# Attention scores of layer 1 in three passes of split halves, and the last layer-0 branch split one unit sooner

### What is the reference?

```python
# D_MODEL 2048, SEQ 256, DEPTH 2, 12 attention heads, each with two maps of 64 channels
for i in range(DEPTH):
    h = _rms_norm(x, pre_norm[i])
    proj = h @ w_in[i]                       # 2048 x 7168
    if i % N_MIXERS == 0:
        tok_out = _short_conv_mixer(...)     # layer 0
    else:
        tok_out = _diff_attention_mixer(...) # layer 1
    cross_out = _memory_cross_attention(q_mem, mem_n, w_kv_mem[i])
    branch = jnp.concatenate([tok_out, cross_out], axis=-1) * jax.nn.silu(gate)
    x = x + _rms_norm(branch @ w_out[i], post_norm[i])

# in _diff_attention, all in float32, q and k after rotary:
scores = jnp.einsum('bqhmd,bkhmd->bhmqk', q_blk, k) * scale   # m: the two maps, d = 64
scores = jnp.where(causal, scores, NEG_BIG)
probs = jax.nn.softmax(scores, axis=-1)
weights = probs[:, :, 0] - lam * probs[:, :, 1]
```

### Which lines change?

Queries and keys after rotary are split, in place, into a high half (ScalarE copy to float32r) and a low half (VectorE subtraction), and the scores are the sum of low x high, high x low and high x high, three float32r matmuls for each plain one, still in two row halves. The splits of the queries hang at unit 1 of the gate group, those of the keys after its last unit. Apart from that, the last branch of layer 0 is split at unit 3 of the first output group; before, ScalarE did it at unit 4 and VectorE at unit 5.

```diff
+    def sb_at(name, shape, at, dt=f32r):
+        return nc.alloc_sbuf_tensor_at(name, shape, dt, offset=at).ap()
+    qT_lo, qT_hi, kT_lo, kT_hi = (sb_at(name, [P, 512], xb_at + 4 * 512 * i)
+                                  for i, name in enumerate(("qT_lo", "qT_hi", "kT_lo", "kT_hi")))
...
         def diff_scores(p, first=False):
-            pe.wait_ge(rope_done, p * 2 + 2)
+            pe.wait_ge(q_lo_ready, p + 1)
+            pe.wait_ge(k_lo_ready, p + 1)
             if not first:
                 pe.wait_ge(o_taken, p)
             for h in range(2):
                 for t in range(TT):
-                    for m in range(2):
-                        o, rows = (score0 if t == 0 else score1)[:, m, h, :], slice(DIFF_DIM * m, DIFF_DIM * (m + 1))
-                        last = mm(o, qT[rows, 256 * h + P * t:256 * h + P * (t + 1)],
-                                  kT[rows, 256 * h:256 * h + P * (t + 1)], start=True, stop=True)
+                    for n, (q, k) in enumerate(((qT_lo, kT_hi), (qT_hi, kT_lo), (qT_hi, kT_hi))):
+                        for m in range(2):
+                            o, rows = (score0 if t == 0 else score1)[:, m, h, :], slice(DIFF_DIM * m, DIFF_DIM * (m + 1))
+                            last = mm(o, q[rows, 256 * h + P * t:256 * h + P * (t + 1)],
+                                      k[rows, 256 * h:256 * h + P * (t + 1)], start=n == 0, stop=n == 2)
...
# ScalarE and VectorE, after the last unit of a column group
+            if n in at:
+                at[n]()
...
# ScalarE
-            at = {4: lambda: branch_high(MIXES - 1)} if g == 0 else {}
+            at = {3: lambda: branch_high(MIXES - 1)} if g == 0 else {}
...
+        def queries_high(p):
+            act.wait_ge(rope_done, p * 2 + 1)
+            run(qT_hi, qT, ACT.Copy).then_inc(qk_hi, 1)
+        def keys_high(p):
+            act.wait_ge(rope_done, p * 2 + 2)
+            run(kT_hi, kT, ACT.Copy).then_inc(qk_hi, 1)
...
-            column_group(G + 2, u + 2 * B_UNITS, s)
+            column_group(G + 2, u + 2 * B_UNITS, s, at={1: lambda: queries_high(p), B_UNITS: lambda: keys_high(p)})
...
# VectorE
-                      at={5: lambda: branch_low(MIXES - 1)} if g == 0 else {})
+                      at={3: lambda: branch_low(MIXES - 1)} if g == 0 else {})
...
+            def queries_low():
+                dve.wait_ge(qk_hi, p * 2 + 1)
+                V_.tensor_tensor(qT_lo, qT, qT_hi.bitcast(f32), SUB).then_inc(q_lo_ready, 1)
+            def keys_low():
+                dve.wait_ge(qk_hi, p * 2 + 2)
+                V_.tensor_tensor(kT_lo, kT, kT_hi.bitcast(f32), SUB).then_inc(k_lo_ready, 1)
-            in_query, in_keys, in_gate = {}, {}, {0: rope_queries, 3: rope_keys}
+            in_query, in_keys, in_gate = {}, {}, {0: rope_queries, 1: queries_low, 3: rope_keys, B_UNITS: keys_low}
```

More of the change, by code:

```diff
@@ L222, in build @@
     b_ready, b_turned, b_hi = sem("branch_rows_ready"), sem("branch_rows_turned"), sem("branch_hi")
+    qk_hi, q_lo_ready, k_lo_ready = sem("qk_hi"), sem("q_lo_ready"), sem("k_lo_ready")
     rope_done, s_done, max_ready, exp_done = sem("rope_done"), sem("score_done"), sem("max_ready"), sem("exp_done")
```

### Where does the old version spend its time?

How to read it: one execution, slowest core, us unless ns; L and a number is a source line. 1 busy time by engine, 2 the same in 40 slices (tenths; PEclk the granted TensorE clock), 3 DMA queues, 4 the chain that set the end, 5 groups by cost and what they waited for, 6 DMA issues and landing times.

```text
span 952.2 us, 12568 instructions
## 1 busy us (share of the span) xinstructions
PE 941.5 (99%) x4788; PEld 797.2 (84%) x4788; DVE 615.0 (65%) x805; ACT 469.1 (49%) x705; POOL 1.2 (0%) x9
## 2 busy tenths in 40 slices
PE   9999999999999999999999999999999999999996
PEld 7888888888888888788888888888888888888885
DVE  5877654754565475555695556457878778886545
ACT  6766534344334434444465455345465465454442
POOL 0000000000000000000000000000000000000000
PEclk9999999999999999999999999999999999999999
DMA  9757457667766666676566646565665755646552
GB/s 336 238 164 260 133 181 210 203 190 220 219 193 184 197 193 211 220 239 235 181 224 192 194 134 209 167 203 166 199 182 156 217 171 166 211 145 203 194 198 89
DMA packets 123870, 186.35 MB, mean 196 GB/s; under 512 B 6765, under 2 KB 66477, under 8 KB 123306
## 3 DMA queue, kind: packets, MB, share of 16 engines
q1 hardware_dynamic: 122138, 178.80, 60.1%
q10 hardware_dynamic: 1680, 6.85, 2.0%
HBM read 178.82 MB, written 2.10 MB: 190 GB/s over the span
## 4 chain that ended last, share of the span: by engine, by line
PE 98%; DVE 1%; ACT 0%; issue 0%; POOL 0%; DVEq 0%; POOLq 0%; ACTq 0%
PE psum L391 22%; PE psum L452 19%; PE psum L453 19%; PE psum L454 19%; PE psum L392 11%; PE psum L403 1%; PE psum L471 1%; PE psum L643 1%; PE psum L496 1%; PE psum L479 1%; PE psum L404 1%; PE psum L507 0%; PE psum L615 0%; PE psum L488 0%; PE psum L625 0%; PE psum L626 0%
## 5 line engine op out<-in xcount | busy, mean ns | idle before, releaser
L996 DVE TENSOR_TENSOR lo_ring<-raw_ring,hi_ring 128x1024 fp32r<-128x1024 f32 x318 | 385.7, 1223 | 272.2 <-ACT hi_ring L692 271.6
L692 ACT ACTIVATE hi_ring<-raw_ring 128x1024 fp32r<-128x1024 f32 x318 | 335.6, 1062 | 407.3 <-PE psum L454 276.1
L391 PE MATMUL psum<-hT_split,hi_ring 128*128 128x512 f32 x832 | 293.0, 397 | 0.0
L392 PE MATMUL psum<-hT_split,lo_ring 128*128 128x256 f32 x832 | 231.5, 278 | 0.0
L452 PE MATMUL psum<-hi_ring,hT_split 128*128 128x512 f32 x480 | 187.5, 391 | 0.0
L391 PEld LDWEIGHTS psum<-hT_split,hi_ring 128*128 128x128 f32 x832 | 156.0, 188 | 37.0 <-issue 2.0
L454 PE MATMUL psum<-hi_ring,hT_split 128*128 128x512 f32 x480 | 186.8, 389 | 0.0
L453 PE MATMUL psum<-lo_ring,hT_split 128*128 128x512 f32 x480 | 186.8, 389 | 0.0
L392 PEld LDWEIGHTS psum<-hT_split,lo_ring 128*128 128x128 f32 x832 | 156.6, 188 | 0.1
L454 PEld LDWEIGHTS psum<-hi_ring,hT_split 128*128 128x128 f32 x480 | 90.1, 188 | 18.9
L452 PEld LDWEIGHTS psum<-hi_ring,hT_split 128*128 128x128 f32 x480 | 90.1, 188 | 18.6
(11 more groups left out here) (195 smaller groups left out, 688.3 us busy)
## 6 DMA issues: line engine op xcount, KB each, us to landing
raw_ring<-in_w_in_dram SPq DMA_DIRECT2D x224, 512.0 KB, 3.9
raw_ring<-in_w_out_dram SPq DMA_DIRECT2D x64, 512.0 KB, 4.1
raw_ring<-in_w_kv_mem_dram SPq DMA_DIRECT2D x30, 512.0 KB, 4.3
layer_area<-layer_area SPq DMA_DIRECT2D x48, 64.0 KB, 3.2
x_residual<-in_conv_w_dram ACTq DMA_DIRECT2D x3, 768.0 KB, 6.1
stage_area<-in_mem_dram SPq DMA_DIRECT2D x8, 256.0 KB, 6.4
x_residual<-in_x_dram SPq DMA_DIRECT2D x2, 1024.0 KB, 8.4
layer_area<-in_post_norm_dram ACTq DMA_DIRECT2D x2, 1024.0 KB, 6.3
```

What stands on the lines that cost most here:

```text
L391: mm(o, hi[:, k, P * c:P * (c + 1)], X[:, kt, :], start=kt == 0, stop=False)
L392: last = mm(o[:, SEQ:], lo[:, k, P * c:P * (c + 1)], X[:, kt, 0:SEQ], start=False, stop=kt == KT - 1)
L692: run(whi[:, slot, :], raw[:, slot, :], ACT.Copy).then_inc(hi_ready, 1)
L996: V_.tensor_tensor(wlo[:, slot, :], raw[:, slot, :], whi[:, slot, :].bitcast(f32), SUB)\
```

### How fast was the old version?

| what | value |
|---|---|
| time, median of 3 | 954.56 us (954.48 to 954.75) |
| time of the profiled execution | 953.99 us |
| its span | 952.2 us |
| TensorE matmul busy | 941.5 us (99%) |
| VectorE busy | 615.0 us (65%) |
| ScalarE busy | 469.1 us (49%) |
| the chain that ended last | PE 98%, DVE 1% |
| of it, the score matmuls (L643) | 1% |
| granted TensorE clock, mean | 0.999 |

### What was expected?

The prediction took TensorE, busy for 99% of the span, to bound the kernel. Waits +8.4, score blocks -1.2 and the sooner branch -1.1 us summed to +6.1 us, giving 960.6 us, range 956.5 to 965.0 us.

### Did it help?

The kernel now needs 1.2% more time.

The changed kernel took 966.64 us (median; its four runs 962.17, 965.75, 967.54 and 967.55 us) against 954.65 us before (954.48 to 954.99): ratio 1.0115, 95% interval 1.0103 to 1.0128. It is slower by 12.0 us, and its runs lie 5.4 us apart, where those of the kernel before lie 0.5 us apart.

The account below looks back on a forecast made before the run.

Parts of the forecast that it names:

- The waits: At the six score blocks TensorE idles for the low keys: first pair about 0.9 us, others about 1.5, +8.4 us.
- VectorE's subtraction of the low queries: Put in before the low keys, it pushes VectorE's sequence back about another 0.6 us in five pairs.
- The score block: TensorE's six score blocks each take an estimated 1.5 us with ends instead of 1.70, -1.2 us in all.
- The branch moved sooner: Splitting the last layer-0 branch sooner removes a wait of 1.31 us less a normal 0.2, about -1.1 us.
- The way named as the strongest to the other side: VectorE catches up before the keys, each wait is 0.9 us, the block takes 1.05 us: 955.0 us, no change.

### Why was the prediction wrong, with its main mechanism right?

The forecast was 960.6 us, 956.5 to 965.0; the kernel took 966.64 us, 12.0 us more than before. That it would be slower, and where most of the loss comes from, held: TensorE, 99% busy before, now stands idle at each of the six score blocks until VectorE has subtracted the low keys. What failed is the step from idle time to cost: the forecast priced each wait at its length alone, and behind some of the waits TensorE's clock fell to half. Here is each step.

**The waits (forecast +8.4 us): held, 8.0 us.** This is the main cause of the loss. In the third block the subtraction of the low keys ends at 726.41 us and the block starts at 726.50, 1.49 us later than it would without the wait; the six waits sum to 8.0 us. With the score block one unit of weights later, and all its work kept, the kernel took 955.84 us instead of 966.64, and TensorE had no idle time in that stretch. The forecast put 0.6 us of five waits down to VectorE's subtraction of the low queries. The size was right, but the cause was only half of it: with that subtraction left out the waits stayed at 7.5 us, since ScalarE's copy of the high queries, placed ahead of a weight conversion and waiting for the rotary, held up VectorE by as much. Only with both gone did they fall to 4.6 us.

**The score block (forecast -1.2 us): mis-sized, +0.4 us.** The forecast counted the columns of the three passes, 1.05 us of them, and guessed 1.5 us with the ends, where the block before cost 1.70 counted in this way. Measured from its start to the next large matmul, the block takes 1.58 us and took 1.51. With the high x high pass alone it takes 0.65 us, so a step (one pass for one head and one half of the queries) costs 0.116 us, and there are 12 in the full block. In the trace the steps over 128 columns follow each other as slowly as those over 256, so the narrower ones save nothing, and three passes of single-pass arithmetic cost slightly more than the plain block did. Steps were the right unit, not columns.

**What idle time does to the clock (not in the forecast): 3.1 us in the trace.** The sum ended with the length of the waits. In the profiled execution the granted clock fell to 0.50 for 3.4 us behind two of the blocks, after waits of 1.65 and 1.49 us. The stretch from one block to the next took 37.30 us in both cases, and 35.76 us before: about 1.5 us more for each fall. With ten useless transposes in place of most of each idle stretch, and the blocks starting as late as they did (7.9 us in all), the kernel took 963.19 us, its runs within 1.3 us of each other, and no fall is in its trace. The loss is 8.9 us there against 12.0. With the same block one unit later and no wait, the clock stayed at 1.00 as well, so it is the idle time and not the block that brings the falls. It is this term that carried the time over the upper bound of 965.0. The changed kernel's runs of 962.17, 965.75 and 967.5 us have mean clocks of 0.997, 0.995 and 0.992 to 0.993; 0.997 is no lower than the kernel before has, and that run is inside the range. Only the run of 965.75 us has a trace, with its two falls; that the fastest had none and the two slowest three is inferred from times and clocks. The page "TensorE: Matmul & The Clock Gate" of the Trainium skill, section "HAM oscillation — how this bites in real kernels", counts the loss as half of the time spent at the low clock. By that the two stretches of 3.4 us would cost 3.4 us, as an estimate; the trace shows 3.1. Which waits have a fall behind them was not found to follow from their length: in the same trace waits of 1.65 and 1.49 us had one, and one of 1.64 us had none.

**The branch moved sooner (forecast -1.1 us): held.** The traces differ by 1.18 us there, and with this part alone the medians are 953.25 against 954.28 us, -1.03 us. The interval of the ratio (0.9981 to 1.0001) just reaches no change, but all ten runs are faster than all 19 of the kernel before.

**The sum.** In the two profiled executions, 965.75 and 953.99 us: waits 8.0, blocks 0.4, two falls 3.1, branch -1.2, some 0.85 that is left and for the most part a slower pace of the large matmuls (below), and 0.6 by which the changed kernel was already later ahead of the branch. That makes the 11.76 us between them. A third fall would bring that to about 967.3 us, near the two slowest runs. The way named as the strongest to the other side, in which VectorE catches up before the keys and each wait is 0.9 us, did not come: only with the queries' split left out were the waits that short (0.57 to 0.94 us).

### What carries over to other kernels?

When an engine that is busy 99% of the time gets a new operand, find the instruction of the other engine that finishes it, add what stands before it in both helpers' programs, and place its use behind that; here one unit later took the loss from 12.0 us to 1.6. A wait of TensorE may cost more than its length: here falls of the clock stood behind waits of 1.5 and 1.65 us, though not behind every wait of that length, and each added about 1.5 us. Runs that spread in steps while their mean clock moves are the sign of it. For small matmuls like these (64 rows, 128 or 256 columns) count steps of load and matmul, not columns.

### What did the runs show that was not expected?

- Short pauses had a clock fall behind them: TensorE was busy for all but some 1.6 us around 685 us, and the granted clock still fell to half, 1.5 us after work had begun again. The waits of up to 0.94 us in the kernel without any split of the queries had no fall behind them in its trace, and its four runs agree within 0.3 us.
- The large matmuls of layer 1 have two paces: a step of a 512-column and a 256-column matmul takes 0.347 us or 0.353 us, for whole stretches, at a granted clock of 1.00 in both. Before, and with the plain scores, each of the five stretches between score blocks takes 35.75 or 35.76 us. With the float32r block in place and no wait, each takes 36.17 or 36.18 us, and layer 1's attention took 2.8 us longer than before, 0.4 of it in the blocks and about 2.4 us from this pace. The other kernels with the float32r block show it in part: over the five stretches 1.6 us with the wait filled, 1.6 with the high pass alone, 1.2 without the low queries, 1.3 without any split of the queries, and 0.6 in the changed kernel beside its two falls. Neighbouring steps at the slow pace, from the kernel with the late block:

```profile
655.24 0.28 PE L399 MATMUL psum<-hT_split,lo_ring 128*128 128x256 f32 x1
...
655.59 0.28 PE L399 MATMUL psum<-hT_split,lo_ring 128*128 128x256 f32 x1
...
655.94 0.28 PE L399 MATMUL psum<-hT_split,lo_ring 128*128 128x256 f32 x1
...
656.30 0.28 PE L399 MATMUL psum<-hT_split,lo_ring 128*128 128x256 f32 x1
```

  655.24 to 656.30 is 1.06 us for three steps. The new score matmuls and the added work of ScalarE and VectorE came in together, and no run separates them as causes; what sets the pace stays open.
